# A feed-forward stage on one Trainium2 core: low parts of the first up-projection tile computed on VectorE, copies ahead of the gate, and eight PSUM banks for the down-projection

### What does this kernel compute?

```python
def trunk_layer(x, pos, conv_prev, ffn_prev, attend, ...):
    B, T = x.shape[0], x.shape[1]
    xn = rms_norm(x, attn_norm_w)
    ...
    h = x + mixed @ w_merge
    hn = rms_norm(h, ffn_norm_w)
    g, val = jnp.split(hn @ w_up, [D_FF], axis=-1)
    g_hist = jnp.concatenate([ffn_prev.astype(x.dtype), g], axis=1)
    g_conv = causal_dwconv(g_hist, ffn_conv_w) + ffn_conv_b
    y = h + (jax.nn.silu(g_conv) * val) @ w_down
    ffn_state = g_hist[:, -(FFN_CONV_WIDTH - 1):]
    return y, k, v, ki, conv_state, ffn_state
```

### Which lines change?

In the first tile (0, 0) the low parts of five weight blocks and of the sum T3 are computed on VectorE instead of GpSimd, each just ahead of the product that needs it; the order of that tile's products changes (P6 before P3), ScalarE's splits and copies follow it, and P4 and P7 swap their places in memory. The second tile's weights are loaded once part of T4 is split. In the second tile (0, 1) ScalarE's copies G1 and V2 come ahead of the first tile's gate and G2 ahead of its SiLU, and VectorE's additions G1 and V2 ahead of the product with the value. The first product waits for seven of eight residual sums instead of all. The down-projection writes its groups to eight PSUM banks in turn instead of two.

```diff
@@ -239,7 +239,7 @@
...
         SP_OFF = {"P1": (12288, 20480), "P2": (14336, 22528), "P5": (8192, 16384), "P6": (10240, 18432),
-                  "P3": (om1, om1 + 2048), "P4": (o1, o1 + 2048), "P7": (orw + 8192, orw + 10240)}
+                  "P3": (om1, om1 + 2048), "P7": (o1, o1 + 2048), "P4": (orw + 8192, orw + 10240)}
...
@@ -364,10 +364,13 @@
...
-        FIRST = ("P1", "P2", "P5", "P3", "P6", "P7", "P4")
+        FIRST = ("P1", "P2", "P5", "P6", "P3", "P7", "P4")
         AFTER = ("P1", "P5", "P6", "P2", "P7", "P3", "P4")
         MAIN = (PS[1], PS[0])
+        DOWN = (PX[0], PX[1]) + tuple(PS[b][:, c, :] for b in (1, 0) for c in range(3))
         W0F = (30, 29)
+        W0L = (25, 29)
+        LOW_0 = {"P5": 17, "P6": 22, "P3": 23, "P7": 28, "P4": 33}
         SUMS = {"P5": 1, "P6": 2, "P7": 3, "P3": 4}
 
...
+        def place_low(i, a, p):
+
+            return W0F[0] + ("P1", "P2").index(p) + 1 if is_first(i, a) else W0L[a] + 7 * i + AFTER.index(p) + 1
...
@@ -581,13 +588,13 @@
...
-            sp.wait_ge(n_lo, 24)
-            sp.wait_ge(n_lop, 8)
+            sp.wait_ge(n_lo, 30)
             for which in range(2):
                 up_weights(0, 1, which)
+            sp.wait_ge(n_lo, LOW_0["P4"])
             with sp.Fori(1, NF // 2) as i:
                 for a in range(2):
-                    sp.wait_ge(w_lo[a], W0F[a] + 7 * i)
+                    sp.wait_ge(w_lo[a], W0L[a] + 7 * i)
...
@@ -1053,7 +1060,10 @@
 
             def product(i, a, p):
 
-                pe.wait_ge(w_lo[a], place(i, a, p))
+                if is_first(i, a) and p in LOW_0:
+                    pe.wait_ge(n_lo, LOW_0[p])
+                else:
+                    pe.wait_ge(w_lo[a], place_low(i, a, p))
...
@@ -1070,7 +1080,7 @@
             def first_up():
 
                 pe.wait_ge(n_lo, 12)
-                pe.wait_ge(h_out, 8)
+                pe.wait_ge(h_out, 7)
                 product(0, 0, "P1")
                 pe.wait_ge(n_acc, 2 * (KD - 1))
                 for q, dst in enumerate((PX[0], PX[1], PS[0][:, 2, :], PS[1][:, 2, :])):
@@ -1080,16 +1090,13 @@
                 product(0, 0, "P2")
...
                 pe.wait_ge(n_rt, 3)
                 product(0, 0, "P5")
+                pe.wait_ge(ps_free[0], copied(0, 0, "G1"))
+                product(0, 0, "P6")
                 pe.wait_ge(ps_free[0], copied(0, 0, "V2"))
                 product(0, 0, "P3")
-                pe.wait_ge(ps_free[0], copied(0, 0, "G1"))
-                pe.wait_ge(n_lo, 20)
-                product(0, 0, "P6")
                 pe.wait_ge(ps_free[0], copied(0, 0, "G2"))
-                pe.wait_ge(n_lop, 8)
                 product(0, 0, "P7")
                 pe.wait_ge(ps_free[1], added(0, 0, "V2"))
-                pe.wait_ge(n_lo, 24)
                 product(0, 0, "P4")
...
@@ -1123,11 +1130,13 @@
...
                     for c in range(NCH):
-                        if not (first and q < 2):
-                            pe.wait_ge(d_px, 24 * i + q - 1)
+                        if not (first and q < 8):
+                            pe.wait_ge(d_px, 24 * i + q - 7)
+                        elif q == 5:
+                            pe.wait_ge(ps_free[0], copied(NF // 2 - 1, 1, "V1"))
...
-                                last = nc.tensor.matmul(PX[q % 2][:, 0:YW], w[:, a, m * P:(m + 1) * P],
+                                last = nc.tensor.matmul(DOWN[q % 8][:, 0:YW], w[:, a, m * P:(m + 1) * P],
...
@@ -1616,8 +1625,7 @@
...
-                t_high(3, kk)
+            t_high(2, 0)
             high(0, 0, "P5")
...
+            for kk in range(1, 4):
+                t_high(2, kk)
+            high(0, 0, "P6")
             copy(0, 0, "G1")
+            copy(0, 0, "V2")
             act.wait_ge(n_acc, 2 * (KD - 1))
             high(0, 0, "P3")
+            t_high(3, 0)
+            t_high(3, 1)
+            copy(0, 0, "G2")
+            t_high(3, 2)
             t_high(3, 3)
-            for kk in range(4):
-                t_high(2, kk)
-            high(0, 0, "P6")
-            copy(0, 0, "V2")
+            act.wait_ge(n_lo, 24)
+            high(0, 0, "P7")
             for kk in range(4):
                 t_high(4, kk)
-            act.wait_ge(n_lo, 24)
-            act.wait_ge(n_lop, 8)
-            high(0, 0, "P7")
+            act.wait_ge(n_lo, 31)
             high(0, 0, "P4")
-            copy(0, 0, "G2")
             high(0, 1, "P1")
             copy(0, 0, "V1")
...
@@ -1650,8 +1661,7 @@
                 j, b = preceding(i, a)
                 then = following(i, a)
                 gate_half(j, b)
-                if not (isinstance(i, int) and i == 0):
-                    act.wait_ge(f_cv, 2 * i + a - 1)
+                act.wait_ge(f_cv, 2 * i + a - 1)
...
@@ -1691,7 +1701,19 @@
...
-            up(0, 1)
+            copy(0, 1, "G1")
+            high(1, 0, "P1")
+            copy(0, 1, "V2")
+            high(1, 0, "P5")
+            gate_half(0, 0)
+            copy(0, 1, "G2")
+            for p in ("P6", "P2", "P7"):
+                high(1, 0, p)
+            silu(0, 0)
+            high(1, 0, "P3")
+            copy(0, 1, "V1")
+            high(1, 0, "P4")
+            put_away(0, 0)
             with act.Fori(1, NF // 2 - 1) as i:
                 up(i, 0)
                 up(i, 1)
...
@@ -1881,11 +1903,6 @@
...
-            def t_low(kk):
-
-                pool.wait_ge(n_hi, t_split(3, kk))
...
@@ -1900,15 +1917,6 @@
 
             low(0, 0, "P1")
             low(0, 0, "P2")
-            t_low(0)
-            low(0, 0, "P5")
-            t_low(1)
-            t_low(2)
-            low(0, 0, "P3")
-            t_low(3)
-            low(0, 0, "P6")
-            low(0, 0, "P7")
-            low(0, 0, "P4")
             for p in AFTER:
                 low(0, 1, p)
             pool.wait_ge(n_rc, 3)
...
                 dve.wait_ge(o_hi, m + 1)
                 nc.vector.tensor_tensor(XL[:, m, C0:T], mt, XH[:, m, C0:T].bitcast(F32), ALU.subtract).then_inc(o_lo, 1)
 
-            def t_sums(kk):
+            def t_sums_3_2(kk):
 
                 w = WV[:, W_FN + kk + 4:W_FN + kk + 5]
                 nc.vector.scalar_tensor_tensor(out=TF[3][:, kk, :], in0=HX[:, kk + 4, HALF:NP], scalar=w, in1=TF[3][:, kk, :],
                                                op0=ALU.mult, op1=ALU.subtract).then_inc(n_t, 1)
                 dve.wait_ge(n_t, t_summed(3, kk))
                 nc.vector.tensor_tensor(TF[2][:, kk, :], TF[3][:, kk, :], TF[2][:, kk, :], ALU.add).then_inc(n_t, 1)
+
+            def t_sum_4(kk):
+
+                w = WV[:, W_FN + kk + 4:W_FN + kk + 5]
                 dve.wait_ge(n_t, t_summed(2, kk))
                 dve.wait_ge(x_in[kk + 4], 48)
                 nc.vector.scalar_tensor_tensor(out=TF[4][:, kk, :], in0=TF[4][:, kk, :], scalar=w, in1=TF[2][:, kk, :],
@@ -2279,29 +2291,48 @@
                                                    in1=B2[0][:, m - 4, :].bitcast(F32), op0=ALU.mult,
                                                    op1=ALU.subtract).then_inc(n_lo, 1)
                     if m < 7:
-                        t_sums(m - 4)
-
-            def sums(i, a):
+                        t_sums_3_2(m - 4)
+                        t_sum_4(m - 4)
+
+            def sums_1_2(i, a):
 
                 n = 4 * (2 * i + a)
                 dve.wait_ge(w_raw[a], 16 * W0F[a] + 32 * (i + 1))
-                g1, g2, v1, v2 = RAWG[a][:, 0:4, :], RAWG[a][:, 4:8, :], RAWV[a][:, 0:4, :], RAWV[a][:, 4:8, :]
+                g1, v1, v2 = RAWG[a][:, 0:4, :], RAWV[a][:, 0:4, :], RAWV[a][:, 4:8, :]
                 nc.vector.tensor_tensor(SW[0][:, :, :], v1, v2, ALU.add).then_inc(u_s, 1)
                 dve.wait_ge(u_s, n + 1)
                 nc.vector.tensor_tensor(SW[1][:, :, :], SW[0][:, :, :], g1, ALU.subtract).then_inc(u_s, 1)
...
-                nc.vector.tensor_tensor(SW[2][:, :, :], g1, v1, ALU.subtract).then_inc(u_s, 1)
-                dve.wait_ge(u_s, n + 2)
-                nc.vector.tensor_tensor(SW[3][:, :, :], g2, SW[1][:, :, :], ALU.subtract).then_inc(u_s, 1)
-
-            dve.wait_ge(mm[0], 30)
-            sums(0, 0)
-            t_sums(3)
-            for j, parts_of in ((2, T2), (4, T4)):
+
+            def sums_3_4(i, a):
+
+                nc.vector.tensor_tensor(SW[2][:, :, :], RAWG[a][:, 0:4, :], RAWV[a][:, 0:4, :], ALU.subtract).then_inc(u_s, 1)
+                dve.wait_ge(u_s, 4 * (2 * i + a) + 2)
+                nc.vector.tensor_tensor(SW[3][:, :, :], RAWG[a][:, 4:8, :], SW[1][:, :, :], ALU.subtract).then_inc(u_s, 1)
+
+            def low(p):
+
+                dve.wait_ge(w_hi[0], place(0, 0, p))
+                nc.vector.tensor_tensor(WP[p][1][:, :, :], source(p, 0), WP[p][0][:, :, :].bitcast(F32),
+                                        ALU.subtract).then_inc(n_lo, 1)
+
+            def t_low(j):
+
                 for kk in range(4):
                     dve.wait_ge(n_hi, t_split(j, kk))
```

(52 more changed lines are left out.)

### Where does the old version spend its time?

The page is one execution under the profiler, slowest core; times in us unless marked ns, Lnnn a source line. Parts: engine busy times, 40 slices in busy tenths (PEclk is TensorE's granted clock), DMA queues, the critical chain, the costliest instruction groups (busy, mean ns, idle before and its releaser), DMA issues.

```text
span 1764.8 us, 31960 instructions
## 1 busy us (share of the span) xinstructions
PE 1689.6 (96%) x11519; PEld 1624.2 (92%) x11519; DVE 1238.4 (70%) x1948; ACT 694.4 (39%) x1054; POOL 892.8 (51%) x475
## 2 busy tenths in 40 slices
PE   7999999999999889999799998999999999899999
PEld 5968999999999778889799988999999999899999
DVE  5569999999899655565543477777777765555555
ACT  4755552232111377786212343444444444211110
POOL 2504762455786466764222246666666666433331
PEclk9999999999999889999999999999999999999999
DMA  5221112121876242232343312221222213522222
GB/s 195 83 70 37 36 48 95 51 61 54 276 230 207 67 142 81 73 96 73 109 144 132 133 60 84 90 78 71 83 71 85 82 71 123 189 96 95 95 77 96
DMA packets 66978, 178.32 MB, mean 101 GB/s; under 512 B 15386, under 2 KB 15514, under 8 KB 66762
## 3 DMA queue, kind: packets, MB, share of 16 engines
q1 hardware_dynamic: 56786, 140.91, 24.3%
q10 hardware_dynamic: 9392, 32.10, 4.8%
q0 software_dynamic: 720, 4.29, 0.6%
HBM read 141.79 MB, written 35.58 MB: 101 GB/s over the span
## 4 chain that ended last, share of the span: by engine, by line
PE 76%; DVE 12%; ACT 3%; issue 3%; SPq 3%; POOL 2%; DMA 1%; ACTq 0%; DVEq 0%; POOLq 0%
PE PS L1065 17%; PE PS L656 15%; PE PX L1130 14%; PE PX L1065 7%; PE PS L991 5%; PE PS L1036 5%; PE PS L944 3%; DVE S L2100 2%; DVE M L2098 2%; PE PS L914 2%; DVE LD L2080 2%; PE PX L927 2%; PE PS L972 2%; PE PS L759 1%; DMA KR<-cache_k 1%
## 5 line engine op out<-in xcount | busy, mean ns | idle before, releaser
L656 PE MATMUL PS<-XH,WHI 128*128 128x346 f32 (+1 forms) x984 | 321.2, 326 | 5.9 <-POOL WLO L1719 4.6
L656 PE MATMUL PS<-XL,WHI 128*128 128x346 f32 (+1 forms) x984 | 318.0, 323 | 0.0
L656 PE MATMUL PS<-XH,WLO 128*128 128x346 f32 (+1 forms) x984 | 317.3, 323 | 0.0
L1719 POOL TENSOR_TENSOR WLO<-WRAW,WHI 128x1024 fp32r<-128x1024 f32 x58 | 143.6, 2476 | 297.8 <-ACT WHI L1158 297.8
L2351 DVE TENSOR_TENSOR HY<-HY,PX 128x344 f32<-128x344 f32 x264 | 135.5, 514 | 115.1 <-PE PX L1130 115.1
L2100 DVE MATCH_REPLACE8 S<-M,S 128x1024 f32<-128x1024 f32 (+3 forms) x224 | 206.3, 929 | 0.0
L2098 DVE MAX8 M<-S 128x8 f32<-128x1024 f32 (+3 forms) x224 | 201.1, 934 | 0.4
L656 PEld LDWEIGHTS PS<-XH,WHI 128*128 128x128 f32 x984 | 186.4, 189 | 15.8 <-issue 9.3
L656 PEld LDWEIGHTS PS<-XH,WLO 128*128 128x128 f32 x984 | 186.5, 190 | 0.0
L656 PEld LDWEIGHTS PS<-XL,WHI 128*128 128x128 f32 x984 | 186.4, 189 | 0.0
L1130 PE MATMUL PX<-FH,DHI 128*128 128x344 f32 x528 | 170.3, 323 | 6.2 <-DVE HY L2351 6.2
(11 more groups left out here) (357 smaller groups left out, 4564.3 us busy)
## 6 DMA issues: line engine op xcount, KB each, us to landing
WRAW<-wtiles SPq DMA_DIRECT2D x49, 512.0 KB, 3.7
KR<-cache_k SPq DMA_DIRECT2D x64, 256.0 KB, 2.9
RING<-cache_v SPq DMA_DIRECT2D x64, 256.0 KB, 2.9
ffn_act<-TG ACTq DMA_DIRECT2D x22, 516.0 KB, 2.7
FRAW<-ffn_act SPq DMA_DIRECT2D x11, 1032.0 KB, 6.9
RAWG<-wtiles SPq DMA_DIRECT2D x22, 512.0 KB, 3.6
RAWV<-wtiles SPq DMA_DIRECT2D x22, 512.0 KB, 4.4
DRAW<-wdown SPq DMA_DIRECT2D x11, 1024.0 KB, 5.0
```

The lines of the kernel that those rows point to most:

```text
L656: last = nc.tensor.matmul(PS[b][:, c, 0:n], w[b][:, kk, :], x[:, kk, t0 + c * n:t0 + (c + 1) * n], start=(kk == 0 and p == 0), stop=(kk == ...
L1719: nc.gpsimd.tensor_tensor(WLO[b][:, :, :], WRAW[b][:, :, :], WHI[b][:, :, :].bitcast(F32), ALU.subtract).then_inc(w_lo[b], 1)
```

### What were the times without the change?

| | |
|---|---|
| median of 3 runs | 1763.23 us (1759.7 to 1764.8) |
| the profiled execution, its own time | 1766.67 us |
| its span in the profile | 1764.8 us |
| PE (TensorE) busy | 1689.6 us, 96% |
| DVE (VectorE) busy | 1238.4 us, 70% |
| ACT (ScalarE) busy | 694.4 us, 39% |
| POOL (GpSimd) busy | 892.8 us, 51% |

### What did the forecast say?

From the feed-forward stage on TensorE was taken to set the time, through its waits and low-clock stretches. 1763.2 - 9.0 (down-projection) - 8.0 (first two up-tiles) = 1746 us, 8 times in 10 between 1740 and 1754 us.

### Did it help?

The edit hardly moved the run time (-0.37%).

With the change the kernel takes 1757.06 us (median of 9 runs, 1753.74 to 1760.87), against 1763.28 us before in the same comparison: ratio 0.9963, 95% interval 0.9948 to 0.9979, 6.2 us less by the medians and about 6.5 us by the ratio. The forecast was 1746 us.

The account below looks back on a forecast made before the run.

Parts of the forecast that it names:

- The down-projection, forecast at 9.0 us: Down-projection: eight banks remove TensorE's 6.2 us wait for VectorE's additions and 2.8 us from half clock, 9.0 us in all.
- The first up-tiles, forecast at 8 us kept of 12 us: First and second up-tile: copy waits, GpSimd's low part and half clock cost 12.0 us; 4 us given back, 8 us kept.
- the new waits that were named: Second tile's first product, first tile's last product, a copy behind the third tile's SiLU: 1 to 3 us each, 4 us together.
- The step that failed: VectorE's chain after the second tile's weights land (sums, 6.6 us reciprocal, gate, convolution) moves forward by only about 4 to 5 us.
- The other side of the prediction: Vector chain never regains slack; twenty later tiles each lose about 1.2 us, 24 us, ending at 1770 us; chance of slower 0.02.

### Why was the prediction right in one half and wrong in the other?

**The cause of what was measured.** The whole gain comes from the eight PSUM banks of the down-projection: put alone into the kernel before, they take 0.58% off (ratio 0.9942, 0.9924 to 0.996), where the full change took 0.37% off (0.9963, 0.9948 to 0.9979). The rearranged first up-tiles alone make the kernel slower by 0.22% (1.0022, 1.0005 to 1.004).

**The down-projection, forecast at 9.0 us: right.** The two waits behind VectorE's additions, 6.2 us, and half of the stretch at half clock, 2.8 us, were counted as gone; the stage from the first down product to the end fell from 262.2 to 252.9 us. It was 252.9 us also with the eight banks alone; with two banks and the up part changed it was 263.8 us. With eight banks TensorE ran on at the full clock while VectorE was still convolving the last tile, and VectorE then caught up: from 1525 us on its additions wait for TensorE's groups again.

**The first up-tiles, forecast at 8 us kept of 12 us: wrong.** The stage from the last residual sum to the first down product went from 461.7 to 463.5 us, 1.8 us the other way. Of the new waits that were named, all three came: 1.2 us before the first tile's last product, 1.2 us before the second tile's first, and one behind the SiLU in the third tile. That last one was 5.8 us, and the forecast had priced all three together at 4 us. One more came that was not named, 4.0 us before the second tile's P7: ScalarE's copy of G2 stood there behind a cast for the next tile that waits for a weight sum, and VectorE takes that sum only behind the reciprocal and the gate.

**The step that failed** is that VectorE's chain from the second tile's weights on (weight sums, reciprocal, gate, convolution) would move forward by 4 to 5 us. Counted from the last residual sum, the weight sums did start 4.0 us earlier, but the reciprocal started only 0.9 us earlier, the convolution ended 2.6 us earlier, and the first SiLU, which ends the chain, started 0.1 us later. Two things used up the lead. The weight sums took 5.8 instead of 2.8 us, since three of the four now ran beside GpSimd's low parts (1.7 to 1.8 us each instead of 0.7 us); the forecast had counted on the low parts that move to VectorE running without GpSimd beside them, which came true (0.7 us each), but had no such term for the weight sums that follow. About 1.6 us of the 3.0 us came back in the gate and the convolution, where some instructions were shorter.

The second thing is ScalarE's new order, which the forecast did not follow: the first SiLU stood behind a cast that waited for TensorE's P7, and then needed its table. The convolution ended at 1088.8 us of the trace after, the SiLU started at 1091.5 us. Before, the table load of 1.28 us lay in the shadow of a wait. The Trainium skill ("ScalarE: Activation LUTs", section "What ACT_TABLE_LOAD costs") gives about 1283 ns for the load itself, and the trace agrees. The drain of about 1380 ns that the same section adds to it does not show here: the SiLU started 1.3 us after the cast had ended.

**Why an unmoved SiLU cancels TensorE's lead.** P7 of a tile needs a bank that ScalarE's copy of G2 frees, and in the third tile that copy stands behind the SiLU of the second. From one SiLU to the next goes a loop through the other engines, and its round from the first tile's SiLU to the second's took 20.0 us after the change and 20.2 us before; TensorE takes 20.1 us for a tile when it doesn't wait. After the change that round ran through GpSimd, which behind the SiLU multiplies by the reciprocal root and writes four low parts; VectorE's next weight sums could begin only after the last of them:

```profile
1100.49 1.28 POOL L1903 TENSOR_TENSOR WP3L<-SW,WP3H 128x512 fp32r<-128x512 f32 x1
...
1101.91 1.66 DVE L2302 TENSOR_TENSOR SW<-RAWV 128x512 f32<-128x512 f32 x1 [2.56 <-POOL WP3L L1903]
```

So nothing was to be had from a lead: the third tile's P7 started 70.7 us after the last residual sum in both kernels. Behind its wait of 5.8 us TensorE then issued 14 matmuls in 3.0 us instead of 26, at a granted clock of 0.50 (1.2 GHz), which the kernel before, arriving just in time, did not. So the fourth tile started 10.1 us after that P7 instead of 8.7 us: 1.4 of the 1.8 us. The other 0.4 us came later, where the trace has no wait of TensorE (a tile takes 20.13 instead of 20.11 us); their cause is not shown.

**What shows that it is the loop.** With the SiLU put ahead of the cast that delayed it, and nothing else, TensorE's wait in the second tile stayed at 4.0 us, yet the third tile's P7 came 2.4 us earlier. With ScalarE's copy of G2 in the second tile put ahead of the cast and the gate that held it, which removes TensorE's 4.0 us there, the P7 came 2.6 us earlier, no more, because the SiLU was 2.6 us earlier there too; a wait of 3.5 us came before the second tile's P4 instead. With the reciprocal cut from 1040 to 8 columns in the changed kernel, the SiLU and the third tile's P7 both came 4.3 us earlier and the stage fell by 3.9 us; 1.8 us of the 4.3 us are VectorE's, the rest is ScalarE's cast, which had less to wait for. The same cut in the kernel before gave nothing (ratio 1.0009, 0.9997 to 1.0022), although a wait of 4.6 us on TensorE went: there the next weight sums had to wait for GpSimd's low part of P3, and TensorE stood 7.2 us at its next copy. So the kernel before was held by two paths of nearly the same length, the reciprocal's and GpSimd's. The change shortened GpSimd's by 4.6 us (its low part of P3 for the second tile ended 34.0 instead of 38.6 us from the last residual sum) and the reciprocal's by only 1.5 us (the weight sums behind the gate started at 38.1 instead of 39.6 us).

**The other side of the prediction**, that the chain would never regain its slack and each of twenty later tiles would lose 1.2 us, did not happen: behind the third tile's P7 TensorE has no wait in the trace any more. VectorE's timeline there shows why, after the change, from the third tile's gate to the fourth's (start us, us, what, idle before):

```profile
1121.52 2.29 DVE L2349 TENSOR_TENSOR G<-G,RB 128x1040 f32<-128x1040 f32 x1
...
1140.90 0.69 DVE L2344 TENSOR_TENSOR G<-G,PX 128x520 f32<-128x520 f32 x1 [1.21 <-PE PX L1075]
1141.63 2.34 DVE L2349 TENSOR_TENSOR G<-G,RB 128x1040 f32<-128x1040 f32 x1
```

A round takes 20.1 us from gate to gate, and in it VectorE waits 1.2 us for TensorE. So here TensorE sets the pace, and the loop by itself would be faster by about that much (an estimate from this one wait): enough to keep up in the later tiles, and not enough to make up 6 us within one tile.

What stays open: how much the up part would bring with the copy of G2 and the SiLU both put ahead of their casts and the weight sums kept clear of GpSimd. These were not tried together, and neither was a reciprocal placed earlier with its full width. Nor is it shown why the slow stretches differ in length.

### What carries over to other kernels?

Before you count a wait on the busiest engine as a gain, find the loop through the other engines that releases it, and time one round of it: if it takes as long as the busy engine's own round, work done sooner is only waited for later, and the wait may cost a stretch at the low clock on top (1.4 us here). Follow the whole chain in the new order, each in-order queue included, to the first point where both kernels do the same thing at the same time; the gain is what that point moves. Spare PSUM banks were the cheap case here: they took away a wait whose releaser caught up by itself.

### What did the runs show of the hardware?

A stretch at half clock did not get longer with the wait before it: behind a wait of 5.8 us on TensorE it was about 3 us long (granted clock 0.50, then 0.99 in the next 3 us) with the full change and about 4 us with the reciprocal cut as well, and behind waits of 3.4 us and 4.0 us, with ScalarE's order altered, about 5.5 and 6 us. VectorE's 128x512 weight sums took 0.7 us alone and 1.7 to 1.8 us beside GpSimd's subtractions, so four of them that started 4.0 us earlier ended only 0.9 us earlier.
